# Layer 1's weights cast from memory to memory one slot ahead, instead of through the weight ring

## What was changed

Layer 0 is cast through the ring and stored as before. For layer 1, GpSimd issues one DMA per block of 128 full rows, from float32 memory to bf16 memory, 120 pieces (somewhat more than one slot) ahead of the first use; eight of them can be under way, and the ninth waits, in GpSimd's own order of instructions, for the one eight before it. Layer 1's first tile then loads bf16 pieces into the ring as every other phase does, waiting for the casts, and its 29.4 MB are no longer stored from the ring.

```diff
+NL1 = 8
+L1_AHEAD = 120
...
-    first = [phases[pc[0]][0] == 0 for pc in pieces]
+
+    first = [phases[pc[0]] == (0, 0) for pc in pieces]
...
+    ahead = []
+    cast_no = {}
+    for i in range(NP):
+        if phases[pieces[i][0]] == (0, 1):
+            for name, r, c0, cn, d in rows(i):
+                if (name, r) not in cast_no:
+                    cast_no[(name, r)] = len(ahead)
+                    ahead.append((name, r, i))
...
-                if ti == 1:
+                if ti == 1 and l == 0:
                     src = piece_no[(number[(0, l)],) + pieces[i][1:]]
                     sp.wait_ge(s_wb[src % NSLOT], store_count[src])
+                if ti == 0 and l == 1:
+                    for (name, r, c0, n, d) in rows(i):
+                        c = cast_no[(name, r)]
+                        sp.wait_ge(s_l1[c % NL1], 16 * (c // NL1 + 1))
...
+            casts_ahead = [0]
+
+            def cast_layer1(upto):
+
+                while casts_ahead[0] < len(ahead) and ahead[casts_ahead[0]][2] <= upto:
+                    c = casts_ahead[0]
+                    name, r, i = ahead[c]
+                    casts_ahead[0] += 1
+                    if c >= NL1:
+                        g.wait_ge(s_l1[c % NL1], 16 * (c // NL1))
+                    g.dma_start(out=B16T[name][r:r + 128, :], in_=F32T[name][r:r + 128, :]).then_inc(s_l1[c % NL1], 16)
+
...
                 load_cast(pieces_used_before(kind, n, j) + CAST_AHEAD)
+                cast_layer1(pieces_used_before(kind, n, j) + L1_AHEAD)
```

More of the change, by code:

```diff
@@ L282, in build_program @@
         s_wc = [sem("w_cast%d" % i) for i in range(NSLOT)]
+        s_l1 = [sem("layer1_cast%d" % i) for i in range(NL1)]
         s_wb = [sem("w_stored%d" % i) for i in range(NSLOT)]
@@ L1026, in pool_program @@
                     ins.then_inc(s_pool_act, 1)
-            assert not todo and bd_loaded == depth
+            assert not todo and bd_loaded == depth and casts_ahead[0] == len(ahead)
         sync_program(nc.sync)
```

## What the kernel has to compute

```python
D_MODEL, BATCH, SEQ, DEPTH = 1024, 8, 4096, 2
D_LRU, D_SC = 1024, 512
D_MIX, D_IN, D_FF = D_LRU + D_SC, 2 * D_LRU + 3 * D_SC, 3 * D_MODEL

for l in range(DEPTH):
    h = rms_norm(x, norm1_g[l])
    z = jnp.einsum('bsd,de->bse', h, w_in[l])
    lru_x, lru_gate, sc_b, sc_c, sc_x = jnp.split(z, splits, axis=-1)
    lru_x = causal_dwconv(lru_x, lru_conv_w[l]) + lru_conv_b[l]
    y_lru = rg_lru(lru_x, lru_wa[l], lru_ba[l], lru_wx[l], lru_bx[l], lru_lambda[l]) \
        * jax.nn.gelu(lru_gate)                 # a gated linear recurrence over positions
    y_sc = sc_b * causal_dwconv(sc_c * sc_x, sc_conv_w[l])
    x = x + jnp.einsum('bse,ed->bsd', jnp.concatenate([y_lru, y_sc], axis=-1), w_out[l])
    h = rms_norm(x, norm2_g[l])
    u = causal_dwconv(jnp.einsum('bsd,df->bsf', h, w_up[l]), ffn_conv_w[l])
    gate, up = jnp.split(u, 2, axis=-1)
    x = x + jnp.einsum('bsf,fd->bsd', jax.nn.gelu(gate) * up, w_down[l])
return rms_norm(x, final_g)
```

## The kernel as it stood

| | us |
|---|---|
| timed runs: median of 3 (lowest, highest) | 3756.8 (3377.42, 3894.48) |
| the profiled execution, its own time | 3371.23 |
| its span, slowest core (core 2) | 3370.2 |
| PE (TensorE matmul) busy | 3245.9 (96%) |
| DVE / ACT / POOL busy | 2408.7 (71%) / 1941.6 (58%) / 1346.2 (40%) |
| DMA, mean of the whole span | 186 GB/s |
| chain that ended last: PE / DMA / POOL | 81% / 9% / 3% |

### One profiled run, no edit

One profiled execution on the slowest core, in us unless ns is written; L12 is line 12 of the kernel. 1 busy time (PEld: TensorE's weight loads), 2 busy tenths in 40 slices (PEclk: granted clock), 3 DMA queues, 4 the chain that ended last, 5 costly groups with the idle time before them and its releaser, 6 DMA issues.

```text
span 3370.2 us, 51878 instructions; the slowest of 8 cores (3357.8 to 3370.2 us)
## 1 busy us (share of the span) xinstructions
PE 3245.9 (96%) x16506; PEld 1614.1 (48%) x16506; DVE 2408.7 (71%) x3714; ACT 1941.6 (58%) x3292; POOL 1346.2 (40%) x1461
## 2 busy tenths in 40 slices
PE   4789999899999999999999999999999999999997
PEld 1344454444445454555555555454555555555543
DVE  4577776667677687777777767777786777777764
ACT  4474656455465656665656556565656564656533
POOL 2555443536353443434242425252433333342422
PEclk8899999999999999999999999999999999999999
DMA  8999778989976556565555555656565555555564
GB/s 179 203 230 236 202 199 209 222 218 210 246 195 196 174 183 187 166 208 169 163 169 162 164 168 157 213 166 206 166 188 166 167 167 171 163 169 164 171 190 142
DMA packets 376634, 625.52 MB, mean 186 GB/s; under 512 B 40112, under 2 KB 120112, under 8 KB 376368
## 3 DMA queue, kind: packets, MB, share of 16 engines
q1 hardware_dynamic: 340368, 562.43, 54.9%
q0 software_dynamic: 36000, 59.78, 11.9%
HBM read 606.32 MB, written 75.50 MB: 202 GB/s over the span
## 4 chain that ended last, share of the span: by engine, by line
PE 81%; DMA 9%; POOL 3%; issue 3%; DVE 2%; ACT 1%; SPq 0%; POOLq 0%; ACTq 0%
PE PS L432 51%; PE PS L556 18%; PE PS L528 8%; DMA X<-xT 3%; DMA wup_b<-WR 2%; PE PS L443 1%; DMA WR<-wout_t 1%; DMA WR<-wup_t 1%; DMA win_b<-WR 1%; POOL Q L1013 1%; PE PS L499 1%; PE PS L493 1%; DVE HS L834 1%; DMA WR<-win_t 1%; POOL ACTB L1023 1%
## 5 line engine op out<-in xcount | busy, mean ns | idle before, releaser
L432 PE MATMUL PS<-HB,WR 128*128 128x458 bf16 (+1 forms) x6768 | 1387.1, 358 | 20.6 <-DMA WR<-wup_t 17.5
L432 PEld LDWEIGHTS PS<-HB,WR 128*128 128x128 bf16 x6768 | 661.2, 98 | 689.2 <-issue 34.6
L1023 POOL TENSOR_TENSOR ACTB<-G,U 128x456 bf16<-128x456 f32 (+1 forms) x432 | 511.7, 1198 | 1100.3 <-ACT G L721 978.8
L432 PE MATMUL PS<-HA,WR 128*128 128x459 bf16 (+3 forms) x3888 | 811.0, 360 | 18.6 <-DMA WR<-win_t 7.4
L873 DVE SCALAR_TENSOR_TENSOR G<-PS,V,G 128x456 f32<-128x456 f32 (+1 forms) x864 | 593.8, 689 | 167.1 <-ACT G L714 144.3
L556 PE MATMUL PS<-ACTB,WR 128*128 128x456 bf16 (+1 forms) x3456 | 696.7, 356 | 5.4 <-POOL ACTB L1023 3.5
L862 DVE SCALAR_TENSOR_TENSOR U<-PS,V,U 128x456 f32<-128x456 f32 (+1 forms) x864 | 594.2, 689 | 144.2 <-ACT U L706 120.4
L714 ACT ACTIVATE G<-PS,V 128x456 f32<-128x456 f32 (+1 forms) x432 | 276.4, 640 | 519.5 <-PE PS L432 512.1
L432 PEld LDWEIGHTS PS<-HA,WR 128*128 128x128 bf16 x3888 | 380.4, 98 | 407.4 <-issue 19.1
L706 ACT ACTIVATE U<-PS,V 128x456 f32<-128x456 f32 (+1 forms) x432 | 275.7, 638 | 385.7 <-PE PS L432 326.0
L556 PEld LDWEIGHTS PS<-ACTB,WR 128*128 128x128 bf16 x3456 | 337.6, 98 | 334.2 <-issue 9.5
(11 more groups left out here) (70 smaller groups left out, 2228.4 us busy)
## 6 DMA issues: line engine op xcount, KB each, us to landing
WR<-wup_b SPq DMA_DIRECT2D x768, 256.0 KB, 2.8
WR<-win_b SPq DMA_DIRECT2D x448, 256.0 KB, 2.8
WR<-wdn_b SPq DMA_DIRECT2D x256, 256.0 KB, 2.9
WR<-wout_b SPq DMA_DIRECT2D x128, 256.0 KB, 2.7
WR<-wdn_b SPq DMA_DIRECT2D x256, 128.0 KB, 2.3
WR<-wup_t POOLq DMA_DIRECT2D x96, 256.0 KB, 7.5
wup_b<-WR SPq DMA_DIRECT2D x96, 256.0 KB, 6.6
WR<-wout_b SPq DMA_DIRECT2D x128, 128.0 KB, 2.6
```

The costliest lines, as they stand in the source:

```text
L432: ins = pe.matmul(PS[b][:, 0:cn], lhsT=wt[:, k * 128:(k + 1) * 128], rhs=src[:, k, c0:c0 + cn], start=(k == 0), stop=(k == KD - 1))
L1023: ins = g.tensor_tensor(out=ACTB[:, u % NACT, 0:w], in0=G[:, u % NGU, 0:w], in1=U[:, u % NGU, 0:w], op=ALU.mult)
```

## Timing with the edit

Change in run time: +2.7%.

The kernel became slower: the ratio of the changed kernel to the kernel before is 1.027, with a 95% interval of 1.0189 to 1.035; the interval leaves out 1, but its lower end is under 2%. The profiled execution has a span of 3468.0 us against 3370.2 us, 97.8 us more. (The plain medians, 3469.98 us after and 3756.8 us before, aren't comparable: executions in which part of the chip ran at a lower clock count in them, and the ratio leaves those out.)

The account below looks back on a forecast made before the run. The prediction took TensorE to bound the kernel: 15 us of waits and 4 us of clock given back, 19 us, less 10 us of overload, about 9 us faster than 3371 us, so 3362 us, range 3338 to 3405.

Parts of the forecast that it names:

- What the change gives back (15 us of waits, 4 us of clock): In layer 1's three cast windows, casts leave TensorE's wait and its clock recovers: about 19 us given back.
- No DMA work is removed, and loads in place of stores cost nothing: Layer 1's first tile: loads go where the stores were; DMA work stays, and no cost was counted for the swap.
- The casts' rate of 147 GB/s: Rate of a cast with all engines on it, from 11.50 MB in 41.9% of 187 us; hardware queue 318 GB/s.
- The overload of one window, 20 us, of which 10 reach TensorE: Where layer 1's casts meet layer 0's `w_down` casts: about 20 us too much DMA, 10 us lost by TensorE.
- a share of 1.11: DMA share forecast for the window of layer 0's `w_down` casts: 0.73 already there plus 0.38 for 10.5 MB more.
- the later windows, called safe at up to 0.97: Slots after the overloaded window: none was forecast to have a DMA share over about 0.97.
- Ten pieces of lead (16 us) let only half of the overload through: In the overloaded window, loads ten pieces ahead and GpSimd busy only 79 us: half reaches TensorE, 10 us.
- The strongest way to the other side: Slower memory-to-memory casts hold GpSimd at the ninth cast; at half rate some 70 us, 3440 us; over 2% slower: 0.12.

## Afterwards

### Why the prediction was wrong

The prediction was 3362 us with a range of 3338 to 3405 us, within 2% as the likeliest; the kernel took 2.7% more than before (1.9 to 3.5%), a profiled span of 3468.0 against 3370.2 us.

**The main cause.** From 187 to 748 us the 16 DMA engines were busy for 0.96 to 1.02 of the time by the profile (0.82 from there to 935 us), and the change let casts compete there with the loads that TensorE lives on. Casts into the ring had waited for ring places; the block casts depend on no place, start a slot early on top of layer 0's last casts, and come up to eight at a time. Stored up pieces then landed in 15.2 us (median, 561 to 748 us) in place of 6.5, while loads run only ten pieces ahead of their use, about 16 us of work. TensorE waited 82.4 us for stored pieces, against 1.4 before. Its granted clock stood at 0.90 to 0.92 in the three windows from 374 us on, against 0.97 to 1.00 before, and the same matmuls took 24.6 us longer.

The runs split the loss in a staircase of ratios to the kernel before. The changed kernel stands at 1.027. With the casts moved back beside their use (28 pieces ahead, not 120) it is 1.0155. With the 29.4 MB of added memory reads replaced by loads from SBUF as well, it is 1.0103. With at most two casts issued at a step as well, it is 1.0034. So the place accounts for about 1.15% of the time (39 us), the added reads for 0.5% (18 us), the bursts for 0.7% (23 us), and 0.3% (11 us) is left. By the intervals of the ratios each step is real and its size is rough: 0.3 to 2.0% for the place, 0.05 to 1.0% for the added reads, 0.2 to 1.2% for the bursts. On the changed kernel directly, loads from SBUF alone gave a ratio of 1.0211 and at most one cast at a step 1.0212, each worth 20 us, as in the staircase; by the times of the executions themselves each is worth some 28 us, so whether the sizes depend on the order of the steps is open.

**What the change gives back (15 us of waits, 4 us of clock): half right, and lost again.** The waits for layer 1's pieces still being cast, 15.5 us, did go. But layer 0's rose from 19.7 to 33.5 us, most of it after the block casts had begun beside its last casts and stores (with the block casts moved back beside their use it was 26.6 us): in all TensorE's waits for pieces being cast went from 35.3 to 33.5 us only. It then waited for stored pieces as well, and the clock got worse: it was lowest, 0.90, where TensorE was busy least. (The 4 us were also small by the prediction's own rows: 6 ns each came from one group of 969 matmuls, and the three windows hold 2732.)

**No DMA work is removed, and loads in place of stores cost nothing: the second half failed.** The change turned 29.4 MB of stores into loads. Extra stores of 12.6 MB in a steady slot of the kernel before cost TensorE nothing and occupied the engines at 389 GB/s, while steady loads pass at about 290 (87.22 MB in 59.9% of 500 us); 12.6 MB of copies from memory to memory cost 4.8 us at 280 GB/s. With layer 1's first loads taken from SBUF, the kernel won back 20 us by the ratio. A store isn't worth a load, though the bytes are equal. The casts' rate of 147 GB/s was a tenth high as well: they moved at 132 from 561 to 748 us.

**The overload of one window, 20 us, of which 10 reach TensorE: this step failed.** The window was the right one, the size and the reasoning were not: it counted what the engines can't do in a slot (a share of 1.11) and took any share under 1 as free. The prediction named the window from 374 to 561 us, and it did lose the most, 34 us (184.17 to 150.24). But the block casts began at 305.8 us, inside a window whose DMA share was already 0.98, which lost another 12 us; and the later windows, called safe at up to 0.97, kept to that share (0.96 and 0.82) and lost 20 and 18 us. Sets of 48 casts put alone into steady slots cost 27 to 39 us each at shares of 0.93 to 0.97. With the casts beside their use and the loads from SBUF, TensorE was 25 and 23 us short at 0.84 and 0.85; with at most two casts at a step as well, 12 and 14 us short at 0.82 and 0.91. The mean share of a window does not show it, since a burst makes single loads late within it (32.6 us to land behind eight casts).

**Ten pieces of lead (16 us) let only half of the overload through: failed.** The median landing of up pieces alone, 15.2 us from 561 to 748 us, eats the 16 us, and one load took 32.6 us as eight casts were issued together. The loads were also issued late. From 374 to 561 us SyncE stood 56.2 us at layer 0's stores out of the ring, up to 14.5 us at one (22.4 us before), and later a single issue of a load held it for up to 12.9 us.

**The strongest way to the other side: the time came near by luck (3440 us), the mechanism was wrong.** It had GpSimd standing at the ninth cast and its products coming late. GpSimd's waits ahead of a block cast are 0.9 us in all. The casts did run slower than those into the ring, by a tenth (132 against 147 GB/s), not by half; the loads behind them were what came late.

**A rival that fell: packet size.** The block casts move in packets of 8.3 KB, the ring's in 1.7 KB. With the same casts split into rows, in packets of 1.8 KB, the ratio was 1.0249 and the loads landed in 15.8 us.

That all queues draw on the same engines is also what the Trainium skill says (DMA: Bandwidth & Descriptors, "Issuing engines are not separate DMA queues"): DMAs issued by different engines "run on the same 16 DMA engines and interleave". The trace agrees: the two queues took 50.7% and 44.4% of the engines in the crowded window.

What stays open: the 0.3% left has no experiment of its own; its trace shows SyncE 16.0 us at block casts that have not landed, and one wait of TensorE of 9.4 us. How much of the lateness of the loads is memory and how much the engines was separated only in part. The crowded windows lie close together on memory's side, by the bytes of both queues: 309 GB/s in the kernel before (187 to 374 us, 12 us lost), 305 after (561 to 748 us), 307 to 319 with a set of casts in a steady slot (27 to 39 us lost). A ceiling of memory near 310 would fit that, and so would the engines' time; with the added reads gone, most of the loss stayed. Why an issue of a load holds SyncE, no run here isolates.

### What to carry to other kernels

A cast that is taken off the critical path still takes its engines with it: before moving one earlier, look at the windows that it moves into, and do not take a DMA share under 1 as room when a stream of loads has a short lead there. In this case a kernel with casts paced by the ring left TensorE 5 us idle in a window of 187 us at 0.94, and kernels with block casts in bursts left it 23 to 29 us idle in windows at 0.82 to 0.86. The ring that seemed to hold the casts back was also what paced them; what is freed of it needs a pace of its own. Count a store turned into a load as added work, and a cast, in engine time, as about two copies.

### What the runs showed of the hardware

- Engine time of a DMA goes by more than the bytes that it writes: in steady slots 389 GB/s for stores from SBUF, 280 for copies from memory to memory, 161 for casts from SBUF (rows of 960 bytes), 132 for casts from memory.
- Packets of 1.8 KB or 8.3 KB made no clear difference to the loads beside them (landing 15.8 and 15.2 us; 13.2 and 10.4 us in steady slots).
- In a crowded stage SyncE itself is held: issuing one load of an up piece took up to 12.9 us (374 to 935 us), where 0.3 us is the median and 0.8 us the most in the kernel before.
- In the window of the extra casts from memory, the memory's side moved 28.25 MB on the loads' queue, and 20.98 read and 10.49 written by casts: 59.7 MB in 187 us, 319 GB/s, with the engines at 0.97 and TensorE 27 us short. The window of copies moved 29.31 + 2 x 12.06 = 53.4 MB, 286 GB/s, and lost 4.8 us. The Trainium skill (HBM Reference, "Specifications (TRN2)") gives about 358 GB/s for each core when both of a pair stream; by that, as an estimate, the slot's 67.2 MB would have taken 188 us and almost fitted. The trace stays below that rate: TensorE was short of loads at 319 GB/s already.
